# Products of a zero tile in TensorE's waits between the head rows and the last group sums of a hybrid encoder step

**Profile.** How to read it: one execution, slowest core, us unless ns; L and a number is a source line. 1 busy time by engine, 2 the same in 40 slices (tenths; PEclk the granted TensorE clock), 3 DMA queues, 4 the chain that set the end, 5 groups by cost and what they waited for, 6 DMA issues and landing times.

```text
span 478.5 us, 7157 instructions; the slowest of 8 cores (475.8 to 478.5 us)
## 1 busy us (share of the span) xinstructions
PE 426.3 (89%) x2722; PEld 364.2 (76%) x2722; DVE 341.9 (71%) x620; ACT 223.5 (47%) x433; POOL 70.7 (15%) x91
## 2 busy tenths in 40 slices
PE   0999999999996958649689978999999999999997
PEld 0768888665654535325489868999999999999997
DVE  2984985594899899982445769988888888753530
ACT  3475244322215644245654446656655656534320
POOL 2899800000021121000003420000000000000000
PEclk9999999999998888857659989999999999999999
DMA  8964933133124100000004574555555556565640
GB/s 181 318 157 111 314 121 89 47 93 103 68 88 152 51 1 0 0 1 3 0 1 132 177 259 147 185 184 186 180 184 177 176 176 169 157 204 159 198 113 24
DMA packets 20475, 60.83 MB, mean 127 GB/s; under 512 B 3240, under 2 KB 6088, under 8 KB 20312
## 3 DMA queue, kind: packets, MB, share of 16 engines
q1 hardware_dynamic: 20440, 60.36, 41.6%
HBM read 58.42 MB, written 1.98 MB: 126 GB/s over the span
## 4 chain that ended last, share of the span: by engine, by line
PE 67%; DVE 22%; ACT 3%; issue 3%; DMA 3%; SPq 0%; DVEq 0%; ACTq 0%
PE bank L234 14%; PE bank L236 14%; PE bank L235 14%; PE bank L1513 7%; PE bank L1456 7%; DVE s_v L1229 3%; DVE s_t L958 2%; DMA w_c<-in_w_c 2%; PE bank L1620 2%; DVE sig L997 2%; DVE pre_ss L1041 2%; PE bank L1569 1%; DVE minus L1056 1%; PE bank L1579 1%; PE bank L1462 1%
## 5 line engine op out<-in xcount | busy, mean ns | idle before, releaser
L1513 PE MATMUL bank<-w_c,pre_raw 128*128 128x256 f32 x224 | 53.3, 394 | 12.2 <-DVE w_c L972 12.2
L1456 PE MATMUL bank<-x_own,w_raw 128*128 128x320 f32 (+3 forms) x192 | 59.0, 464 | 0.0
L1513 PEld LDWEIGHTS bank<-w_c,pre_raw 128*128 128x128 f32 x224 | 43.3, 197 | 19.5 <-issue 13.9
L234 PE MATMUL bank<-xf_hi,w_hi 128*128 128x264 f32 (+1 forms) x184 | 53.5, 291 | 3.6 <-DVE xf_lo L1379 3.1
L236 PE MATMUL bank<-xf_hi,w_lo 128*128 128x264 f32 (+1 forms) x192 | 55.2, 288 | 0.0
L235 PE MATMUL bank<-xf_lo,w_hi 128*128 128x264 f32 (+1 forms) x184 | 52.9, 288 | 0.0
L1456 PEld LDWEIGHTS bank<-x_own,w_raw 128*128 128x128 f32 x192 | 35.8, 190 | 20.0 <-issue 6.7
L234 PE MATMUL bank<-xf_hi,w_hi_more 128*128 128x262 f32 (+1 forms) x168 | 47.8, 284 | 1.4 <-DVE w_lo L966 1.4
L235 PE MATMUL bank<-xf_lo,w_hi_more 128*128 128x262 f32 (+1 forms) x168 | 47.7, 284 | 0.0
L236 PE MATMUL bank<-xf_hi,w_lo_more 128*128 128x264 f32 (+1 forms) x160 | 45.5, 284 | 0.0
L580 POOL TENSOR_TENSOR w_lo<-w_raw,w_hi 128x1024 fp32r<-128x1024 f32 x7 | 17.9, 2554 | 164.1 <-ACT w_hi L673 164.1
(11 more groups left out here) (283 smaller groups left out, 1090.1 us busy)
## 6 DMA issues: line engine op xcount, KB each, us to landing
w_raw<-in_w_gu SPq DMA_DIRECT2D x24, 512.0 KB, 3.4
w_raw_more<-in_w_gu SPq DMA_DIRECT2D x20, 512.0 KB, 3.3
pre_raw<-in_x_pre SPq DMA_DIRECT2D x14, 512.0 KB, 11.0
w_raw<-in_w_z SPq DMA_DIRECT2D x12, 512.0 KB, 3.5
w_raw<-in_w_o SPq DMA_DIRECT2D x8, 512.0 KB, 4.1
w_raw_more<-in_w_dn SPq DMA_DIRECT2D x8, 512.0 KB, 3.8
w_raw<-in_w_dn SPq DMA_DIRECT2D x8, 512.0 KB, 3.8
x_own<-in_x_own SPq DMA_DIRECT2D x4, 480.0 KB, 13.1
```

The costliest lines, as they stand in the source:

```text
L234: pe.matmul(out, s_hi, m_hi, start=first, stop=False)
L1456: ins = pe.matmul(b[:, 0:n], raw[raw_slot(u)][:, c], x_own[:, k, at:at + n], start=(k == 0), stop=(k == KD - 1))
L1513: pe.matmul(b[:, 0:D_CONV], pre_raw[j % PRE_RAW][:, k, :], wc[:, k, :], start=(k == 0), stop=(k == KD - 1))
```

**Old kernel.**

| | before |
|---|---|
| median of 2 runs | 480.22 us (479.77 to 480.66) |
| profiled execution | 480.25 us, span of its slowest core 478.5 us |
| PE busy | 426.3 us (89%), 2722 instructions |
| DVE busy | 341.9 us (71%) |
| ACT busy | 223.5 us (47%) |
| granted TensorE clock, mean of each core | 0.935 to 0.943 |

**Computes.**

```python
def encoder_layer(x, state, p, prompt):
    z = rmsnorm(x, p['norm_mix']) @ p['w_in']
    za, zg, zq, zk, zv, zc = jnp.split(z, SPLITS, axis=-1)
    a, conv_new = causal_dwconv(za * jax.nn.sigmoid(zg), conv_past, p['conv_a_w'], p['conv_a_b'])   # 31 taps
    o_a = jax.nn.silu(layernorm(a, p['conv_a_ln_g'], p['conv_a_ln_b']))
    q = rmsnorm(zq.reshape(bsz, l, N_HEADS_Q, HEAD_DIM), p['q_norm'])
    k = rmsnorm(zk.reshape(bsz, l, N_HEADS_KV, HEAD_DIM), p['k_norm'])
    o_b, k_new, v_new = banded_window_attention(q, k, v, past_k, past_v, p['attn_sinks'], p['rel_bias'], prompt)
    o_c, re_new, im_new = s5_mixer(zc, ssm_re, ssm_im, ...)      # complex diagonal scan, GELU, sigmoid GLU
    mixed = jnp.concatenate([rmsnorm(o_a, g[:D_CONV]), rmsnorm(o_b, g[D_CONV:D_CONV + D_ATTN]),
                             rmsnorm(o_c, g[D_CONV + D_ATTN:])], axis=-1)
    x = x + mixed @ p['w_out']
    h = rmsnorm(x, p['norm_ffn'])
    gate, ffn_new = causal_dwconv(h @ p['w_gate'], ffn_past, p['ffn_conv_w'], p['ffn_conv_b'])
    return x + (jax.nn.silu(gate) * (h @ p['w_up'])) @ p['w_down'], ...
```

**Change tried.** A 128x128 tile `nought` is set to zero by GpSimd at the start. A helper `busy` multiplies it by itself, with 128 columns in float32. It is called: 7 times ahead of the head rows, into a bank not yet in use; 6, 2 and 3 times ahead of the scores of blocks 1, 2 and 3, and twice each ahead of turning the probabilities of blocks 0 and 1, as additions of zero to the convolution's open sum; 12 times ahead of the scores of the last block, into the bank of the next sum; and 10 times between the group rows and the last two group sums, into a bank of the scores. That makes 44 products. Nothing else is moved.

```diff
--- before.py
+++ after.py
@@ -375,6 +375,7 @@
         A.sb(f"s5_{n}", [P, PAIRS]) for n in ("step", "ar", "th", "th2", "mag", "turns", "over", "sin", "cos", "nr", "t0", "t1", "t2", "t3",
                                               "rden", "c0r", "c0i"))
     jm = A.sb("tile_mag", [P, PAIRS, PT])
+    nought = A.sb("nought", [P, P])
     h0 = [A.sb(f"h0_{i}", [P, PAIRS]) for i in range(2)]
 
     a = Arena(nc, ut_at, v_at_from)
@@ -631,7 +632,7 @@
         for t in q_by:
             pool.memset(t[:, SAMPLE, :, DEC:CHUNK], 0.0).then_inc(s_zero, 1)
         pool.memset(v_new[:], 0.0).then_inc(s_zero, 1)
-        for t in bd + cd:
+        for t in bd + cd + [nought]:
             pool.memset(t[:], 0.0).then_inc(s_zero, 1)
         first_turn()
         for n in (1, 2, 4, 8, 16):
@@ -1516,6 +1517,11 @@
             pe.wait_ge(s_padd, j + 1)
             pe.matmul(b[:, D_CONV:D_CONV + 1], pss[j % 2][:], ones[:, 0:1], start=True, stop=True).then_inc(*fill("pre", j))
 
+        def busy(b, n, first=True):
+
+            for _ in range(n):
+                pe.matmul(b[:, 0:P], nought[:], nought[:], start=first, stop=first)
+
         def conv(k0, k1):
 
             b = slot(("conv", 0))
@@ -1658,6 +1664,8 @@
             if u == Z["v"]:
                 for i in range(2):
                     turn_values(i)
+        pe.wait_ge(s_zero, 10)
+        busy(bank[6], 7)
         for i in range(1 + QT):
             head_row(i)
         state_output(0)
@@ -1667,9 +1675,15 @@
         conv(0, PE_TAPS)
 
         for i in range(STEPS + 3):
+            if 0 < i < 4:
+                busy(slot(("conv", 0)), (0, 6, 2, 3)[i], first=False)
+            if i == STEPS - 1:
+                busy(claimed(pe, "sum_a", 0), 12)
             if 0 < i < STEPS:
                 scores(i)
             if 2 <= i < STEPS + 2:
+                if i < 4:
+                    busy(slot(("conv", 0)), 2, first=False)
                 turn_probs(i - 2)
             if i >= 3:
                 weighted(i - 3)
@@ -1687,6 +1701,7 @@
         group_sum(1, qz, 6)
         for g in range(2):
             group_row(g)
+        busy(bank[3], 10)
         group_sum(2, hsq, 8)
         group_sum(3, uT, 10)
         for g in range(2, 4):
```

**Estimate beforehand.** VectorE was taken to bound 160 to 209 us, TensorE's own chain at its low clock from 209 us. 480.2 - 1.3 (head rows) - 2 (209 to 222 us) - 2.3 (group sums, output projection) = 474.6 us, range 471.3 to 479.0.

**Effect.** About level: a run takes 0.39% less time than it did.

| | before | after |
|---|---|---|
| median | 481.78 us (42 runs) | 480.11 us (43 runs) |
| ratio of after to before | | 0.9961, 95% interval 0.9949 to 0.9973 |
| profiled execution: span of the slowest core | 478.5 us (core 5) | 477.9 us (core 2) |
| spans of the eight cores | 475.8 to 478.5 us | 472.8 to 477.9 us |
| granted TensorE clock, mean of each core | 0.935 to 0.943 | 0.949 to 0.954 |

A forecast was written before the change was run, and what follows sets the result against it.

The forecast's parts named there:

- Cost: Nearly all products lie in idle time, about 0.5 us each at low clock, 0.26 at full; worst overrun 0.6 us.
- Head rows: At the head rows, most of VectorE's later 1.48 us wait for the S5 output goes: 1.3 us gained.
- 209 to 222 us: TensorE's busy stretch at clock 0.55: turns, weighted values and sum save 5 us at full clock; 2 us taken.
- Last group sums and output projection: Last two sums save 2.6 us at full clock, output projection behind them another 1 us; 2.3 us taken of both.
- The feed-forward stage keeps what is won: Behind the output projection, the feed-forward stage keeps the time gained earlier; no size of its own.
- The way to the other side: Clock falls at the same points; products only delay scores and sums by 1 to 2 us: 481.5 us; slower by over 2% 0.02.

**Why the prediction was wrong.**

The forecast was 5.6 us off 480.2 us, as 1.3 us at the head rows, 2 us between 209 and 222 us and 2.3 us at the last group sums and behind them, with the products themselves free. The kernel became faster by 1.9 us (ratio 0.9961), at 480.11 us, above the range that ended at 479.0 us. The forecast counted down from a median of two runs, 480.22 us, where 42 runs gave 481.78 us; counted down from that, the range would have ended at 480.6 us, above the measured time. So the base decided on which side of the bound the time fell, but the gain is a third of the forecast whatever the base, and that lies in the terms of the sum.

The main cause of the measured gain: ten products of zeros, run in the wait of 4.4 us ahead of the last two group sums, brought TensorE back from 1.2 to 2.4 GHz for the first of them. The first fell from 2.69 us to 1.47 to 1.76 us on seven cores of eight, and the way from there to the output projection from 6.89 to 5.73 us. With only these ten products the ratio was 0.9968 (0.9945 to 0.9992). With the other thirty-four alone it was 1.0003 (0.9985 to 1.0022).

The main failed step is the term of 2 us between 209 and 222 us, which took for granted that the clock raised by the twelve products ahead of the last scores would last into the busy chain behind them.

- **Cost: right.** The prediction held the products to be free in their waits. One took 0.43 us at the low clock (ten in 4.32 us) and 0.24 us at the full one (twelve in 2.94 us), where it had 0.5 and 0.26 us. The twelve took up to 5.5 us in theirs and the last scores started no later on the mean of the cores (54.91 us behind the first head row, against 55.04). The ten took 3.1 to 4.5 us, and the first sum behind them started 4.4 us behind the end of the group row on every core, as before.
- **Head rows: 1.3 us forecast, 0.1 us found.** The step took VectorE's wait of 1.48 us for the S5 output, seen on the slowest core, as the gain of the kernel. That wait was 0.3 to 1.5 us on the eight cores, and a core that waited 1.11 us made the stretch as fast as those that waited 0.3 us. Before the change five of eight cores already made the way from the first head row to the last scores in 54.8 us, which is as short as any core made it in any kernel here. Only the other three had up to 0.9 us to win, and one still took 55.65 us after it. The prediction itself said that VectorE paces the part from 160 us on.
- **209 to 222 us: 2 us forecast, 0.05 us found.** The failed step is that products ahead of the last scores would carry the clock into the chain behind them; the prediction named the short wait behind the scores, but not that the clock would fall in it. The products did raise the clock: the scores took 0.92 instead of 1.65 us on six cores. But TensorE then waits about 2 us for ScalarE with nothing to do, and on seven of eight cores the turned probabilities behind it ran at 1.2 GHz (0.45 us for the first), as before. Nor did that chain run just as before: the convolution's sum had the full clock on two cores, where five had it before the change, while the group sum with 24 records fell from 3.60 to 2.83 us in the mean, and the two cancel. In the kernels without the twelve it was nine cores of sixteen, in those with the twelve and nothing right behind the scores six of twenty-four; why is not shown. With eight more products right behind the last scores, in just that wait, the turned probabilities had the full clock on five cores and the convolution's sum on all eight, and the stretch from the last scores to the last two sums went from 30.73 to 30.07 us. A full clock there was worth less than its face value, since part was given back at the 24-record sum (3.78 us in the mean), ahead of which four cores waited 1.6 us for ScalarE. Besides, the clock of 0.55 that the term started from was the lowest of eight; their mean was 0.72.
- **Last group sums and output projection: 2.3 us forecast, 1.3 us found.** Right mechanism, half the size. The sums gave 1.16 us of the 2.6 us that the prediction counted for them at the full clock. Where the clock rose within the ten products they were done early, 1.0 to 1.2 us stayed empty, and the second sum still took 2.64 to 2.70 us on those five cores (on a sixth the clock did not rise at all). The prediction laid that risk on the one-column products; with fourteen products in place of ten the second sum took 1.48 to 1.69 us on all cores, so those alone are not the cause. The way to the output projection then took 4.46 us, 2.4 us less than before, and the ratio was 0.9946 (0.9923 to 0.9969), though on three cores the fourteen delayed the first sum by 0.4 to 0.7 us. Filling the wait helps, but why the clock held is not settled: on two cores the ten left 1.5 us empty and both sums still had the full clock. The other 1 us, in the output projection, did not come: from its first product to the first of the feed-forward network the mean was 28.45 us before and 28.33 us after.
- **"The feed-forward stage keeps what is won": borne out.** With the ten alone the mean span of the cores over the timed runs fell by 1.2 us (475.6 against 476.8 us), about as much as the stretch ahead of the output projection (6.89 to 5.54 us).
- **The way to the other side** (the clock falls at the same points and the products only delay) is seen in no stretch of the table for the measured change. It is seen where products were added: eight more behind the last scores ran at the low clock on three cores and held up the next product by 2.2 us.

With both waits filled, by 56 products, the stretch from the last scores to the output projection went from 37.67 to 34.28 us and the ratio was 0.9902 (0.9862 to 0.9941), close to the forecast 0.988. That closeness is partly luck, since the head rows (55.04 to 55.00 us) and the output projection (28.45 to 28.82 us) gave nothing of their terms in that kernel. What the forecast priced in the late chain is a change that keeps the clock through it, and this one leaves two holes in it.

The Trainium skill ("TensorE: Matmul & The Clock Gate", section "What's actually happening") says that the low clock is the default which activity releases, and that the window of the activity monitor runs freely and is not reset when a kernel starts. This case agrees with the first: products of zeros raised the clock. The second it does not measure by itself, but it fits that eight cores with one program were granted 0.55 to 0.81 in the same 13.8 us of their spans. The same page's section "Why this matters for your kernels" advises against idle gaps between bursts of products. Here waits of 2.0 us, with 0.9 us of work and another wait ahead of them, were enough: of the six cores whose last scores had the full clock, five had the low one behind that wait.

What stays open: the 22 products ahead of the head rows and in the first waits of attention. Taking them out of the 56 cost 0.2 us in the head rows' stretch of the profile, but 1.4 us in the mean span of the cores over few timed runs (474.9 against 473.5 us, the ratio 0.9970 with an interval from 0.9926 to 1.0015). And some of the time of single executions moves in the output projection, which took 28.0 to 29.3 us before and 27.0 to 29.9 us after on different cores; on the two slowest after the change TensorE waited 2.6 us for VectorE within it, where no single wait before was above 1.1 us. No cause of that was tested.

**What to carry to other kernels.**

In this kernel filling TensorE's waits with idle products paid only for the busy chain directly behind the filled wait: a block with 2 us unfilled behind the next short work won nothing, and one with about 1.1 us unfilled behind it won half. Count the products so that they reach the end of the wait even when the clock rises under them, since each then takes 0.24 us instead of 0.43, and check what they delay where it does not rise. Compare all cores: a full clock in one place can be paid for with a low one in the next. Read the granted clock on every core before pricing such a change: the slowest core's page shows the core with the worst luck.

**What was unexpected of the hardware.**

One and the same program had the clock raised and lowered at different places on different cores of one execution. Between the last scores and the last two group sums, the best core took 28.9 us and the worst 31.9 us, before the change; the two cores at 29 us had the full clock both in the convolution's sum and in the 24-record sum, the other six in only one of them. Products whose two factors are zero raised the clock: in the block of twelve, 0.60 of full speed over the block and 0.87 behind it, on a core that had 0.50 in the chain that followed. And a block of ten, done in 3.49 us because the clock rose within it, left the second sum at 2.70 us, where the same block run wholly at the low clock in 4.32 us had both sums done in 1.47 and 1.48 us; done sooner still, in 3.11 us, it had them short again.
